# Turning a closed group's factors ahead of the next items' scores in the prompt's attention of a hybrid decoder layer

**Profile.** How to read it: one execution, slowest core, us unless ns; L and a number is a source line. 1 busy time by engine, 2 the same in 40 slices (tenths; PEclk the granted TensorE clock), 3 DMA queues, 4 the chain that set the end, 5 groups by cost and what they waited for, 6 DMA issues and landing times. The chain is left out here.

```text
span 2265.0 us, 32090 instructions
## 1 busy us (share of the span) xinstructions
PE 2130.3 (94%) x12018; PEld 1748.4 (77%) x12018; DVE 931.0 (41%) x1810; ACT 447.6 (20%) x983; POOL 544.3 (24%) x525
## 2 busy tenths in 40 slices
PE   5999999899788888999999999899999999999996
PEld 5978887676465556888888778688888888888885
DVE  4352114662455656321212457533333333534544
ACT  1530001422355544100000133201101010000002
POOL 5031220023411113412111564222222322000121
PEclk9999999987899999999999999999999999999998
DMA  9621213566300000112120442111111111122422
GB/s 258 179 93 38 56 38 90 156 158 178 105 1 1 1 1 20 38 29 56 28 56 19 119 119 83 38 38 55 37 37 48 45 37 37 52 91 88 154 89 91
DMA packets 244765, 161.60 MB, mean 71 GB/s; under 512 B 34659, under 2 KB 234885, under 8 KB 244590
## 3 DMA queue, kind: packets, MB, share of 16 engines
q1 hardware_dynamic: 229500, 138.85, 22.1%
q0 software_dynamic: 5008, 18.45, 2.4%
q10 hardware_dynamic: 10146, 2.80, 0.7%
HBM read 147.52 MB, written 16.71 MB: 73 GB/s over the span
## 5 line engine op out<-in xcount | busy, mean ns | idle before, releaser
L3336 DVE TENSOR_TENSOR big<-big,ps 128x264 f32<-128x264 f32 x308 | 131.8, 429 | 352.8 <-PE ps L2996 351.3
L2996 PE MATMUL ps<-hT,ring 128*128 128x264 f32 x1056 | 251.4, 388 | 10.6 <-ACT hT L3138 10.6
L3623 PE MATMUL ps<-big,ring 128*128 128x264 f32 x1056 | 240.6, 388 | 2.5 <-PEq L3851 2.5
L2996 PEld LDWEIGHTS ps<-hT,ring 128*128 128x128 f32 x1056 | 201.8, 191 | 45.8 <-ACT hT L3138 11.1
L3623 PEld LDWEIGHTS ps<-big,ring 128*128 128x128 f32 x1056 | 201.7, 191 | 37.6 <-issue 2.8
L2996 PE MATMUL ps<-big,ring 128*128 128x264 f32 x928 | 223.1, 389 | 4.3 <-PEq L3851 4.3
L210 PE MATMUL ps<-hT,ring 128*128 128x264 f32 x912 | 213.8, 392 | 3.9 <-PEq L3851 2.5
L210 PEld LDWEIGHTS ps<-hT,ring 128*128 128x128 f32 x912 | 175.8, 193 | 36.5 <-issue 4.1
L2996 PEld LDWEIGHTS ps<-big,ring 128*128 128x128 f32 x928 | 176.3, 191 | 34.5 <-issue 4.7
L210 PE MATMUL ps<-big,ring 128*128 128x264 f32 x816 | 184.7, 386 | 0.0
L210 PEld LDWEIGHTS ps<-big,ring 128*128 128x128 f32 x816 | 155.0, 190 | 26.5
(11 more groups left out here) (473 smaller groups left out, 2941.5 us busy)
## 6 DMA issues: line engine op xcount, KB each, us to landing
ring<-in_w_ada SPq DMA_DIRECT2D x44, 512.0 KB, 5.7
ring<-in_w_in SPq DMA_DIRECT2D x34, 512.0 KB, 5.0
ring<-in_w_ff_down SPq DMA_DIRECT2D x16, 1024.0 KB, 4.9
ring<-in_w_ff_gate SPq DMA_DIRECT2D x22, 512.0 KB, 4.0
ring<-in_w_ff_up SPq DMA_DIRECT2D x22, 512.0 KB, 5.2
ring<-in_w_out SPq DMA_DIRECT2D x16, 512.0 KB, 5.3
ring<-in_w_ff_down SPq DMA_DIRECT2D x8, 768.0 KB, 4.2
x_kept<-big SPq DMA_DIRECT2D x2, 2112.0 KB, 7.4
```

The lines of the kernel that those rows point to most:

```text
L2996: ins = pe.matmul(ps[:, b, 0:NH], w[:, k, :], cols[:, k, :], start=k == 0, stop=k == 3)
L3336: dve.tensor_tensor(to, x, ps[:, bank[j], 0:NH], ALU.add).then_inc(f_joined, 1)
L3623: ins = pe.matmul(ps[:, bank(n, j), 0:NH], w[:, k, :], cols[:, k, :], start=c == 0 and k == 0, stop=c == 2 and k == h - 1)
```

**Old kernel.**

| what | value |
|---|---|
| median of 3 runs | 2266.75 us (2266.01 to 2271.41) |
| the profiled execution | 2266.64 us, span 2265.0 us |
| mean granted TensorE clock | 0.971 |
| TensorE matmul busy, whole span | 2130.3 us (94%) |
| the factors' transposes, line 2388 | 64 instructions in 16 groups, 10.5 us, first at 624.7, last at 885.2 us |
| TensorE busy from 680 to 720 us | 35.74 of 40 us, granted clock 1.00 |

**Reference program.**

```python
def nsa_core(q, qpos, ck, cv, gather_slc, n_slc, wk, wv, wpos):
    s = jnp.einsum('btghd,bngd->btghn', q, ck)              # compressed keys
    ...
    p = masked_softmax(s, cvalid[None, :, None, None, :])
    o_cmp = jnp.einsum('btghn,bngd->btghd', p.astype(cv.dtype), cv)
    ...
    s = jnp.einsum('btghd,btgkrd->btghkr', q, sk).reshape(B, T, NSA_GROUPS, NSA_HPG, -1)
    p = masked_softmax(s, svalid)                            # selected blocks
    o_slc = jnp.einsum('btghm,btgmd->btghd', p.astype(sv.dtype), sv.reshape(B, T, NSA_GROUPS, -1, HEAD_DIM))
    s = jnp.einsum('btghd,bsgd->btghs', q, wk)
    ...
    p = masked_softmax(s, wvalid[None, :, None, None, :])    # sliding window
    o_win = jnp.einsum('btghs,bsgd->btghd', p.astype(wv.dtype), wv)
    return o_cmp, o_slc, o_win
...
o_nsa = gates[:, :, 0] * o_cmp + gates[:, :, 1] * o_slc + gates[:, :, 2] * o_win
```

**Change tried.** In TensorE's order of work, the transposes of a closed group's factors stand ahead of the scores that are issued in the same step. They stood behind these scores, just ahead of the next item's pieces. The orders of the other engines, the semaphores and the counts they wait for are the same.

```diff
             for x, y in enumerate(turned):
+                if x and closes(turned[x - 1]):
+                    factors(group(turned[x - 1]))
                 for z in ahead[x + 1]:
                     score(z)
-                if x and closes(turned[x - 1]):
-                    factors(group(turned[x - 1]))
                 for p in of_item[y]:
                     turn(p)
                     if last is not None:
```

**Forecast.** The prediction took a loop of scores, maxima, exponentials and next scores to set the pace around a closed group. It summed 4 x (2.5 + 0.5) = 12 us of gain, predicting 2255 us, range 2250 to 2262.

**Outcome.** New time over old: 0.9938, so faster.

The kernel after takes 2254.74 us (median of 20 runs, 2239.63 to 2259.01), beside 2268.24 us before (20 runs, 2255.81 to 2275.09): a ratio of 0.9938, 95% interval 0.9923 to 0.9953, or 13.5 us less. That is faster by 0.6%. Executions of one kernel fall into two groups by the mean clock that TensorE was granted, and within each the gain is alike: 12.2 us at 0.966 to 0.971 (median 2256.7 us of 14 runs after, 2268.9 us of 16 of the runs of before that were timed beside the experiments) and 13.7 us at 0.975 to 0.979 (2243.4 us of 6, 2257.0 us of 9).

What follows compares the result with a forecast made beforehand.

Steps and rivals of the forecast that it cites:

- The transposes fall into idle time: At third-tile closings, 0.66 us of factors' transposes fall into the 0.99 us TensorE waits for exponentials before the scores.
- The copy is hidden behind the scores: After the transposes, ScalarE's 0.60 us copy runs behind 1.56 us of scores, removing the next piece's 0.69 us bank 4 wait.
- the four that have no scores: Closings of the window's last tile, one per head: no scores in their step, so nothing changes.
- The factors are ready in time: At the moved transposes: GpSimd has factors ready at 691.3 us, transposes run at 693.0 us, so no wait is expected.
- the strongest way to the other side: Factors or bank 4 not ready ahead of scores: 1 us at 12 closings, 2278 us; slower by over 0.3%: 0.04.
- The first term that was too small: Third-tile closings, both branches, 4 heads: next piece about 1.35 us earlier, about 1.25 us left because VectorE's maxima do not move.
- the general sentence: Around a closed group, a loop of scores, maxima, exponentials and next scores sets the pace, not TensorE's throughput or any engine.
- The second term that was too small: Selected branch's last tile, 4 heads: the 0.69 us wait goes, scores come 0.66 us later; counted as 0.5 us gained.

**Why the prediction was right, and where its terms were too small.**

Forecast were 2255 us, in a range from 2250 to 2262 us, from a sum of 12 us; measured were 2254.74 us, 13.5 us (10.7 to 17.5 us by the interval) less than before. That the number came out within 0.3 us is luck in part: the forecast took 12 us off the 2266.75 us of three runs, and over 20 runs the kernel before took 2268.24 us, so 1.5 us more to start from made up for 1.5 us more of gain. The main cause: at the closing of a group TensorE waited 0.69 us for ScalarE's copy of the factors, and at a third tile also 0.99 us for exponentials ahead of the next scores; the new order puts the transposes into the wait for exponentials and the copy under the scores: this gives 1.33 us at each of 8 closings (query tile 3 of 0 to 7, called the third tile, of both branches in 4 heads) and 0.75 us at each of 4 (the selected branch's last tile), 13.6 us by the timelines.

- *The transposes fall into idle time.* The prediction put them into the 0.99 us in which TensorE waits for exponentials ahead of the scores. The trace after shows that wait at 0.41 us, with the transposes running just before, and the scores 1.87 us behind the values, as before. With the new order and one wait added, so that the scores came only behind the copy, each third-tile stretch was still 0.85 us shorter than before and the attention 6.7 us. About half of the gain is this.
- *The copy is hidden behind the scores.* The prediction let ScalarE's copy of 0.60 us run under scores of 1.56 us, so that the next piece no longer waits for bank 4. The wait for that copy went from 11.0 us at 16 closings to 2.8 us at the four that have no scores, where the prediction expected no change and the stretch is 3.17 us in both. This is the other half: 13.6 us less the 6.8 us (8 x 0.85) that were left when the scores waited for the copy. That TensorE's wait for the copy was the cost was shown the other way round as well: in the old order, with that wait and the transposes' signal taken out at all 16 closings, the attention was 14.4 us shorter at a like clock.
- *The factors are ready in time.* The prediction expected no wait for GpSimd, and the strongest way to the other side was such a wait, at 2278 us. After the change GpSimd is done at 706.06 us at a third tile and the transposes start at 707.71 us, right behind the values, with no idle time. At the selected branch's last tile it was closer, as GpSimd has other work just ahead: it is done at 697.48 us, and by 0.32 us the wait did not arise. From the timeline after:

```profile
696.29 1.19 POOL L2296 TENSOR_TENSOR big<-big,gates 128x256 f32<-128x256 f32 x2
...
697.80 0.66 PE L2388 MATMUL ps<-ident,big 128*128 128x128 f32 x4
```

- *The first term that was too small: 1.25 us at a third tile.* The prediction counted the next piece 1.35 us earlier and took 0.1 us off, because VectorE's maxima of the scores in between do not move. They do not, but they cost nothing. Timeline of VectorE and ScalarE, after, at the selected branch's third tile:

```profile
679.63 0.14 DVE L2479 DVE_READ_ACCUMULATOR2_ANT big<- 128x1 f32 x1
...
679.98 0.91 ACT L2426 ACTIVATE big<-ps,big 128x768 f32<-128x768 f32 x1
680.55 0.14 DVE L2479 DVE_READ_ACCUMULATOR2_ANT big<- 128x1 f32 x1
...
680.85 0.91 ACT L2426 ACTIVATE big<-ps,big 128x768 f32<-128x768 f32 x1
```

  The two maxima are done 0.21 and 0.16 us before ScalarE, which copies the piece first, begins the exponentials that need them. So these moved with the piece, and the next scores with them: 1.33 us. With it falls, in part, the general sentence that not TensorE but the loop of scores, maxima and exponentials sets the pace. The loop does so ahead of the third-tile scores, where TensorE waited 0.99 us. Between the closing and the next scores TensorE goes from piece to values to piece to scores without idle time in both kernels, and the exponentials that free the banks are done just in time: 0.05 us before these scores at the selected branch (681.86 and 681.91 us), 0.21 us at the window (713.07 and 713.28 us).
- *The second term that was too small: 0.5 us for the selected branch's last tile.* The prediction let the scores, which come 0.66 us later there by its count (0.59 us in the trace), cost part of the 0.69 us. It was 0.75 us: with the new order at this closing alone the stretch was 3.85 us for 4.60 us, the waits behind it were the old ones, and the attention was 3.0 us shorter. Nothing waited for these scores that early.

So the kinds of the closings and the mechanism were right, and two terms were small, 1.25 for 1.33 us and 0.5 for 0.75 us: 12 us for 13.6 us.

TensorE stood idle in both waits because its fixed order gave it nothing else to do. The Trainium skill, page "PSUM — Partial Sum Buffer", section "Engine vs sequencer instructions", states that matmuls start and complete in program order. The trace agrees: in the kernel before, the values of a piece whose copies were done at 693.46 us came at 697.65 us, in line behind a piece that waited 0.69 us for bank 4. The page "Perfetto Trace Analysis" of the Trainium skill, section "Optimization Strategy", says to look for the gaps of an engine and the semaphore that each one waits for; here the gaps of 0.99 and 0.69 us, with their releasers, are where the forecast began.

Of the 27.0 us between the two profiled executions only 14.9 us lie in the attention. 12.3 us lie ahead of it, in instructions that are the same in both, with a granted clock of 0.50 before and 0.85 after from 500 to 520 us, and are no effect of the change: with the old order the attention started at 604.29 us, and with the new order and the added wait, also at 0.50 in that stretch, at 607.34 us.

**What to carry to other kernels.**

Say that an engine works in a fixed order, and that one short step fills a buffer which another engine must empty before the next step can use it. Put that short step ahead of independent work, and not directly ahead of the step that wants the buffer. The work then hides the emptying, and if the work itself waits for something, the short step is hidden too. Compare, for each place, the idle time ahead of the independent work with the length of the short step, and the length of the independent work with that of the copy; places without independent work gain nothing (the window's last tile: 3.17 us before and after). Look as well at when the short step's inputs are ready: at one kind of closing here only 0.32 us were to spare. Judge by start-to-start stretches at the changed place, since single executions can differ by 12 us elsewhere.

**What was not expected of the hardware.**

- A wait cost TensorE somewhat more than the idle time shown. The profile shows 0.69 us of it; where the new order hid the wait at the selected branch's last tile, the stretch got 0.75 us shorter. The transposes' row lasts 0.66 us, but scores that follow it without a wait start 0.58 us behind it (697.80 to 698.38 us), where the piece that waited started 1.34 us behind it: 0.76 us more.
- TensorE's clock falls at some changes of head and not at others, at the same place of the same work. Windows at the three changes of head of one kernel, the old order with nothing waiting for the copy:

```profile
671.60:675.10 3.50, 3.43 (x35) 2.42 (x35) 3.29 (x13) 2.21 (x9) 0.00 (x0) 1.00 0.02 5
737.20:740.70 3.50, 3.43 (x35) 2.42 (x35) 3.30 (x13) 2.21 (x9) 0.00 (x0) 1.00 0.00 0
802.80:806.30 3.50, 3.42 (x35) 2.42 (x35) 3.30 (x13) 2.21 (x9) 0.00 (x0) 1.00 0.00 0
```

  There it stayed at 1.00 three times. In the kernel before it was 0.54 behind two of the three changes of head and 1.00 behind the third, each time after an idle time of 1.11 us ahead of the second scores. What decides it stays open; each fall cost 1.52 to 1.57 us in the traces.
